# First weight loads issued without waiting for x, and the log-sigmoid instructions moved into the first SwiGLU block

**Profiler page.** One profiled execution on the slowest core, in us unless ns is written; L12 is line 12 of the kernel. 1 busy time (PEld: TensorE's weight loads), 2 busy tenths in 40 slices (PEclk: granted clock), 3 DMA queues, 4 the chain that ended last, 5 costly groups with the idle time before them and its releaser, 6 DMA issues.

```text
span 1430.6 us, 21264 instructions; the slowest of 8 cores (1427.1 to 1430.6 us)
## 1 busy us (share of the span) xinstructions
PE 1290.7 (90%) x7590; PEld 644.8 (45%) x7702; DVE 534.8 (37%) x897; ACT 546.9 (38%) x720; POOL 119.9 (8%) x229
## 2 busy tenths in 40 slices
PE   4799999956667999999999999998899999999996
PEld 3344444422223444444444444455666644444443
DVE  3411111247887531121232222157655443121123
ACT  3611111358897631111331112144688753111112
POOL 2111100001111100000001111110000010000000
PEclk9799999978776999999999999999899999999998
DMA  8999860216787954541338998950200347452002
GB/s 193 170 174 156 142 115 8 37 30 83 106 132 133 176 112 81 102 85 30 61 58 137 163 157 141 175 90 15 60 2 2 60 69 122 80 102 42 1 15 103
DMA packets 41661, 133.13 MB, mean 93 GB/s; under 512 B 7704, under 2 KB 10960, under 8 KB 41432
## 3 DMA queue, kind: packets, MB, share of 16 engines
q0 software_dynamic: 33168, 119.81, 50.8%
q1 hardware_dynamic: 7664, 11.73, 2.5%
q10 hardware_dynamic: 728, 0.23, 0.1%
HBM read 245.22 MB, written 6.32 MB: 176 GB/s over the span
## 4 chain that ended last, share of the span: by engine, by line
PE 76%; ACT 11%; DVE 7%; issue 5%; DMA 1%; ACTq 1%; DVEq 0%
PE pss L527 40%; PE pss L560 20%; PE pss L738 3%; PE pss L880 3%; PE pss L905 2%; PE pss L836 2%; ACT s_hT L1022 2%; PE pss L502 1%; DVE s_xn L1356 1%; PE pss L623 1%; PE pss L469 1%; ACT s_ra L1128 1%; ACT s_ra L1122 1%; ACT s_tm L1131 1%; PE pss L636 1%
## 5 line engine op out<-in xcount | busy, mean ns | idle before, releaser
L527 PE MATMUL pss<-s_hT,s_unit 128*128 128x512 bf16 x2757 | 609.8, 380 | 12.2 <-ACT s_hT L1022 5.5
L527 PEld LDWEIGHTS pss<-s_hT,s_unit 128*128 128x128 bf16 x2816 | 274.3, 98 | 338.5 <-issue 15.1
L560 PE MATMUL pss<-s_act,s_unit 128*128 128x512 bf16 x1375 | 310.8, 379 | 1.8
L1424 DVE TENSOR_TENSOR s_act<-s_sg,pss 128x512 bf16<-128x512 f32 x176 | 120.7, 688 | 468.9 <-PE pss L527 439.6
L1069 ACT ACTIVATE s_sg<-pss 128x512 f32<-128x512 f32 x176 | 104.3, 596 | 454.8 <-PE pss L527 454.8
L560 PEld LDWEIGHTS pss<-s_act,s_unit 128*128 128x128 bf16 x1408 | 137.2, 98 | 162.3
L1004 ACT ACTIVATE s_sq<-s_xT 128x512 bf16<-128x512 f32 x104 | 63.7, 627 | 280.0 <-DVE s_xT L1373 273.0
L1373 DVE SCALAR_TENSOR_TENSOR s_xT<-pss,s_coefg,s_xT 128x512 f32<-128x512 f32 x96 | 70.7, 749 | 236.7 <-PE pss L560 214.0
L1209 ACT ACTIVATE s_PT<-pss,s_maskb 128x1024 bf16<-128x1024 f32 x96 | 103.1, 1111 | 26.7 <-PE pss L880 26.4
L1855 POOL DMA_DIRECT2D s_unit<-ffn_w_gu x88 | 46.8, 540 | 518.5 <-PE pss L527 206.0
L623 PE MATMUL pss<-s_hT,s_unit 128*128 128x512 bf16 x253 | 67.4, 430 | 9.1 <-ACT s_hT L1022 7.4
(11 more groups left out here) (159 smaller groups left out, 834.9 us busy)
## 6 DMA issues: line engine op xcount, KB each, us to landing
s_unit<-ffn_w_gu POOLq DMA_DIRECT2D x88, 512.0 KB, 9.3
s_unit<-mod_w POOLq DMA_DIRECT2D x72, 512.0 KB, 11.2
s_unit<-ffn_w_down POOLq DMA_DIRECT2D x32, 704.0 KB, 7.5
s_xtok<-xin SPq DMA_DIRECT2D x8, 512.0 KB, 11.7
s_unit<-lru_w_in POOLq DMA_DIRECT2D x16, 256.0 KB, 6.7
y<-s_ytok SPq DMA_DIRECT2D x8, 512.0 KB, 2.7
s_unit<-att_w_qkv POOLq DMA_DIRECT2D x6, 512.0 KB, 13.9
s_unit<-lru_w_out POOLq DMA_DIRECT2D x4, 512.0 KB, 8.1
```

Of the source, the lines that this page charges most:

```text
L527: mm = PE.matmul(ps[b][:], sv[:, dc, g, :], hT[:, dc, half(tt)], start=(dc == 0), stop=(dc == DC - 1))
L560: mm = PE.matmul(ps[b][:], sv[:, fc, :], act[tt][:, fc, :], start=(fc == 0), stop=(fc == FC - 1))
L1424: DVE.tensor_tensor(out=act[tt][:, j, :], in0=sg[k % 4][:], in1=p[:], op=ALU.mult).then_inc(prod_at[f], 1)
```

**Timings so far.**

| what | value |
|---|---|
| measured time, median of 3 | 1432.74 us (1432.51 to 1432.78) |
| span of the profiled execution | 1430.6 us |
| busy: TensorE, VectorE, ScalarE, GpSimd | 90%, 37%, 38%, 8% |
| first weight load issued by GpSimd | at 17.18 us |
| log-sigmoid on VectorE | 18.77 to 25.59 us |
| VectorE's first copy of x | at 25.53 us |
| last of the eight first modulation units used | at 47.80 us, released by its DMA |
| first matmul of the first SwiGLU block | at 51.59 us |
| TensorE busy in 60 to 70 us | 9.95 of 10 us |
| x tiles, issue to landing | 6.3 to 13.3 us, issued from 1.1 to 5.8 us |

**Task.**

```python
def sub_in(x, g, m, sidx):
    shift, scale = m[:, sidx, 0], m[:, sidx, 1]
    return rmsnorm(x, g[sidx]) * (1 + scale[:, None, :]) + shift[:, None, :]
def swiglu(h, w_gu, w_down):
    gt, up = jnp.split(h @ w_gu, 2, axis=-1)
    return (jax.nn.silu(gt) * up) @ w_down
...
# layer 0: modulation -> SwiGLU -> RG-LRU -> SwiGLU
m = jax.nn.silu(cvec) @ w + b
xs = xs + 0.5 * sub_gate(ms, 0) * swiglu(sub_in(xs, g, ms, 0), ffn_w_gu[layer, 0], ffn_w_down[layer, 0])
...
# inside the RG-LRU block: the only use of log_sigmoid
log_a = LRU_C * r * jax.nn.log_sigmoid(lam.astype(F32))[:, None, None, :]
a = jnp.exp(log_a)
```

**Patch.** GpSimd's wait on the sixth tile of x is taken out, so its first 13 loads are issued as soon as the engine starts. VectorE's log-sigmoid instructions become a function of their own, called in the first SwiGLU block after the product of step 6. ScalarE's two instructions that feed them stay where they are.

```diff
@@ in dve_ffn, after the product of step k
                 for m in mods_after(f, k):
                     dve_mod(m)
+                if f == 0 and k == 6:
+                    dve_lambda()
...
-        def dve_program():
...
+        def dve_lambda():
+
             DVE.wait_ge(lam_a, 2)
             DVE.tensor_scalar_add(out=t2[:], in0=t1[:], scalar1=2.0).then_inc(lam_d, 1)
             DVE.wait_ge(lam_d, 3)
...
             DVE.tensor_scalar_mul(out=Lc[:], in0=Lc[:], scalar1=4.0).then_inc(lam_d, 1)
+
+        def dve_program():
...
+            DVE.wait_ge(cpack_at, 3)
+            DVE.tensor_scalar_mul(out=lw[:], in0=convw_sb, scalar1=link_sb[:, 0:1]).then_inc(lam_d, 1)
+            DVE.tensor_scalar_mul(out=hgb[:], in0=gateb_sb, scalar1=0.5).then_inc(lam_d, 1)
             for tc in range(8):
                 p, s_full, n = whole(("xi", tc, 1))
...
         def pool_program():
 
-            POOL.wait_ge(xtok_in[5], 16)
             for key in loads:
```

More of the change, by code:

```diff
@@ L1815, in dve_program @@
             DVE.tensor_scalar_mul(out=Lc[:], in0=Lc[:], scalar1=4.0).then_inc(lam_d, 1)
+        def dve_program():
+            DVE.memset(ones_f[:], 1.0).then_inc(ones_at, 1)
+            DVE.memset(eps_sb[:], EPS).then_inc(ones_at, 1)
+            DVE.memset(qh[:], 0.25).then_inc(ones_at, 1)
+            DVE.memset(ones_b[:], 1.0).then_inc(ones_at, 1)
+            DVE.wait_ge(const_in, 16 * N_CONST)
+            DVE.tensor_copy(out=ident_b[:], in_=ident[:]).then_inc(ones_at, 1)
+            for i, n_ in enumerate(stg_n):
+                p, s_full, n = whole(("stg", i))
+                DVE.wait_ge(s_full, n)
+                DVE.tensor_copy(out=cpack[:, i * 128:i * 128 + n_], in_=p[:, 0:n_]).then_inc(cpack_at, 1)
+            DVE.wait_ge(cpack_at, 3)
+            DVE.tensor_scalar_mul(out=lw[:], in0=convw_sb, scalar1=link_sb[:, 0:1]).then_inc(lam_d, 1)
+            DVE.tensor_scalar_mul(out=hgb[:], in0=gateb_sb, scalar1=0.5).then_inc(lam_d, 1)
             for tc in range(8):
```

**Predicted.** It took one serial chain to the first SwiGLU block's start as the bound, later work TensorE-bound: matmuls starting 1.4 us later plus 2.4 us for the first eight, about +3.8 us, giving 1436.5 us, range 1430.0 to 1441.0.

**After the run.** New time over old: 1.0048, so close to no change.

The changed kernel takes 1439.49 us (median of 4, 1438.65 to 1439.91) against 1432.62 us (also a median of 4): 1.0048 times the kernel before, 95% interval 1.0036 to 1.0060. That is 6.9 us slower. All ratios leave out the runs in which cores of one die or both had a lower granted clock; with one constant late these were three of six, so its three other times stand there instead of a median.

What follows compares the result with a forecast made beforehand.

Steps and rivals of the forecast that it cites:

- The queues take turns by packet, not by time: DMA queues at the start: turns go by packet, so x's 72 packets an engine need 40 us.
- X, late by the sharing, sets the start: Before the first SwiGLU block: x in near 42.5 us instead of about 19, matmuls near 53 us, 1.4 us later.
- The first eight matmuls follow ScalarE's 0.73 us a tile, 2.4 us more: First SwiGLU block: its first eight matmuls go at 0.73 us per hT tile instead of 0.43, 2.4 us more.
- The log-sigmoid in the block costs nothing: First SwiGLU block: about 7 us of VectorE work moved there meets some 10 us of slack, effect near zero.
- The start before was set by the weights' landing: First SwiGLU block before the change: starts at 51.59 us, when the weights issued at 17.18 us have come in.
- The other side: Rival for the start: queues share engine time evenly, x in by about 30 us, 2 to 3 us saved; faster 0.17.
- a lull of the DMA engines: Between x and the weights, 15 to 20 us: engines 0.56 busy, so 2.2 us can be won.

**Why the prediction was right, and where it wasn't.**

The forecast was slower by 3.8 us, to 1436.5 us (range 1430.0 to 1441.0); measured was 6.9 us slower, 1439.49 us. The direction was right, and so was the mechanism in kind: loads that share the DMA engines come in later. The step that named the load at the gate was wrong, and two sizes were off. That the forecast still came near is in part luck.

**The main cause.** Without GpSimd's wait the weight loads run beside the first loads, and the last of the twelve small constants (0.23 MB in all), without which TensorE transposes nothing, is in at 27.7 us instead of 15.5. All that leads to the first SwiGLU block hangs on them. With the log-sigmoid moved, the wait kept and only the last constant issued late (constants complete at 27.4 to 32.5 us, x landing as before) the kernel took 1441.6 to 1441.8 us, 0.64% over the kernel before: late constants alone make such a loss. With the weight loads held until the constants were in, and all else as in the changed kernel, it took 1431.89 us (ratio 0.9998): the loss was gone.

**The queues take turns by packet, not by time: right, as far as the counts show.** DMA queues of the changed kernel, first in 2.5 to 27.5 us, then in 0 to 130 us (packets, MB, share of 16 engines):

```profile
q0 software_dynamic: 606, 2.23, 54.2%
q1 hardware_dynamic: 861, 3.15, 42.2%
q10 hardware_dynamic: 728, 0.23, 4.6%
```

```profile
q0 software_dynamic: 4823, 18.12, 84.6%
q1 hardware_dynamic: 1152, 4.19, 10.7%
q10 hardware_dynamic: 728, 0.23, 0.9%
```

While the constants waited, the three queues moved like numbers of packets (38, 54 and 45 an engine: near to equal, not equal), though a packet of weights held an engine for 0.542 x 25 x 16 / 606 = 0.36 us, one of x for 0.422 x 25 x 16 / 861 = 0.20 us and one of constants for 0.046 x 25 x 16 / 728 = 0.025 us. So 728 / 16 = 45 small packets an engine cost some 45 turns of each of the others: 45 x (0.36 + 0.20) = 25 us. The Trainium skill, page "DMA: Bandwidth & Descriptors", section "Queues, rings and completion order", says that each engine goes round the queues that have work and switches at packets; these counts agree with it in the main.

**X, late by the sharing, sets the start: the step that failed.** The forecast took it that x, slowed by the sharing to 42.5 us, holds up the start. It used the constants as its evidence for the sharing and then did not apply the same arithmetic to them: 45 x (0.36 + 0.20 + 0.025) = 26 us, which with a start at 2.5 us is about 29 us (27.7 measured). In the changed kernel x is in by about 38.2 us (forecast 42.5), before its last tiles are wanted, since constants at 27.7 us hold back even the first. With x's first four tiles transposed before the constants are awaited, the kernel took 1435.52 us, 0.26% over the kernel before: half of the loss went. So x's own lateness is worth some 3.6 us, and only shows once the constants are out of the way. The forecast of 52.2 us for the first hT tile nearly met the 51.92 measured, by luck: it had x 4.3 us too late, and the wrong wait in front. Its sum also has 1.1 us that it doesn't explain: 42.5 + 8.6 is 51.1, not 52.2.

**The first eight matmuls follow ScalarE's 0.73 us a tile, 2.4 us more: mis-sized.** The eight hT tiles took from 51.92 to 59.77 us, 7.85 us instead of 8 x 0.73 = 5.8, because ScalarE waits for VectorE's coefficients, which stand behind the products of x and its norm in VectorE's order. The trace of the kernel before has the same 7.85 us, from this line to 48.47 + 2.93 = 51.40 us:

```profile
43.55 1.50 ACT L1029 ACTIVATE s_hT<-s_xn,s_coef 128x512 bf16<-128x512 f32 x2
```

The first eight matmuls of the block end near 59.91 + 0.43 = 60.3 us, against 51.59 + 8 x 0.43 = 55.0 before: 5.3 us later, not 3.8. They were also slow for longer. Windows of the kernel before, then of the changed one (clock third from the right; 0.50 is 1.2 GHz and 1.00 is 2.4 GHz):

```profile
54.00:56.00 2.00, 2.00 (x7) 0.73 (x6) 0.00 (x0) 1.94 (x3) 0.00 (x0) 0.66 1.07 162
56.00:58.00 2.00, 2.00 (x12) 0.87 (x10) 0.96 (x2) 0.74 (x2) 0.00 (x0) 1.00 1.04 176
```

```profile
60.00:62.00 2.00, 2.00 (x5) 0.69 (x5) 1.68 (x3) 1.81 (x3) 0.00 (x0) 0.50 1.00 166
62.00:64.00 2.00, 2.00 (x6) 0.73 (x5) 0.27 (x1) 1.98 (x3) 0.00 (x0) 0.50 1.00 174
64.00:66.00 2.00, 2.00 (x10) 0.91 (x9) 0.81 (x2) 1.08 (x2) 0.00 (x0) 0.95 1.12 193
```

TensorE reached full clock at about 55.4 us before, in the middle of its busy stretch from 51.59 us; in the changed kernel it started by fits at 53.71 us, went on without gaps from 57.80 us, and got full clock near 64.2 us. Behind the first eight matmuls that is 64.2 - 60.3 = 3.9 us at half clock instead of 55.4 - 55.0 = 0.4, and half of the 3.5 us between them is lost work, about 1.8 us; the forecast had no term for it. By this estimate the shift is 5.3 + 1.8 = 7.1 us, near the 7.25 us by which the later products are shifted in the same two traces (below) and the 6.9 us of the medians. It compares one core before with one after; by core, the first SiLU moved by 6.9 to 9.9 us.

**The log-sigmoid in the block costs nothing: right, with one slip.** VectorE's products of steps 6 and 9 (start, duration, instruction), before and then after:

```profile
77.76 0.69 DVE L1424 TENSOR_TENSOR s_act<-s_sg,pss 128x512 bf16<-128x512 f32 x1 [2.76 <-PE pss L527]
...
88.49 0.69 DVE L1424 TENSOR_TENSOR s_act<-s_sg,pss 128x512 bf16<-128x512 f32 x1 [3.14 <-PE pss L527]
```

```profile
85.01 0.69 DVE L1424 TENSOR_TENSOR s_act<-s_sg,pss 128x512 bf16<-128x512 f32 x1 [2.77 <-PE pss L527]
85.61 0.27 DVE L1782 TENSOR_SCALAR s_lt<-s_lt 128x16 f32<-128x16 f32 x1
...
92.24 1.29 DVE L1424 TENSOR_TENSOR s_act<-s_sg,pss 128x512 bf16<-128x512 f32 x2
...
95.74 0.69 DVE L1424 TENSOR_TENSOR s_act<-s_sg,pss 128x512 bf16<-128x512 f32 x1 [2.21 <-PE pss L527]
```

The instructions delay the product of step 7 and a little that of step 8, but the shift is 7.25 us on both sides of them, and TensorE shows no wait from 60 to 210 us: the block didn't stall. The slip: the forecast said that once x is late its copies no longer wait on the series; they would have. With the wait taken out and the series left in front the kernel took 1443.65 us, 4.2 us more than with both parts of the change. With the wait kept, moving the series did nothing (ratio 1.0000), as TensorE then waited for the first gate/up weights until 50.62 us.

**The start before was set by the weights' landing: half right.** On the slowest core the first matmul did start late, at 51.59 us, with the first hT tile ready since 44.3, while four other cores with their hT tiles as early, or later, began at 47.2 to 48.2 us. The trace names the hT tiles as the releaser; but in the program this matmul waits only for the first of them and for the first gate/up unit, so what came late was the unit. The late start cost less than it looks, as an earlier one leaves the first eight matmuls to the pace of the hT tiles, the last of which was done at 51.4 us: the down projection began at 209.6 us on this core, and at 207.3 us on the one that had begun at 47.21. So two limits lay within a few us of each other, the chain from the constants and the weights' landing. With the series moved and the wait kept (1432.35 us), the three slowest cores began the matmuls at 50.6 to 51.6 us and the down projection at 209.7 to 209.9 us, no earlier than before.

That is not the whole account. In that run and in the one with the weights issued right behind the constants (at 15.48 us on the first core instead of 17.18; 1431.89 us), the first SiLU came some 2 us earlier than before on the mean of the eight cores (54.3 and 54.4 us against 56.4) and the down projection 1 us earlier, but the query projection of the attention block no earlier (948.2 and 947.9 us against 947.6). What took the small gain back behind the first block stays open.

**The other side**, 2 to 3 us saved if the queues shared engine time evenly, didn't come about. The constants needed only 0.046 x 25 = 1.1 us of the engines and had 4.6% of their time while they waited; with even shares they would have been in long before 27.7 us.

**What to carry to other kernels.**

Before bulk loads are let in early, look for the small loads that the first instructions wait for, and count their turns: packets per engine times the sum of one packet of each busy queue. Their bytes didn't show it here: 0.23 MB took until 27.7 us. Putting the bulk loads behind that small load, not behind the large one, brought the time back (ratio 0.9998). Filling a lull of the DMA engines is no gain if what fills it is not what the chain waits for.

**What the runs showed of the hardware that had not been expected.**

A load of 16 KB in 32 rows, the only work of its queue, issued at 25.32 us while weights were streaming, was in at 32.18 us: 6.9 us (6.3 to 8.0 on the eight cores). Its 48 packets are three an engine; three turns beside weights would be 3 x (0.36 + 0.025) = 1.2 us. So counting turns gives the time of many small packets (26 us reckoned, about 25 measured), but not that of a few; what makes up the rest is not known. In the changed kernel the same load, again the last constant, took 20.1 us from issue to landing behind constants, x and weights.
